# Products that nobody reads on TensorE in the routing stage of a mixer and mixture-of-experts block

### Which function is being tuned?

```python
h = x + concat(y_lru, y_att) @ w_out          # the mixer's output
hn2 = rms_norm(h, norm2_g)
p_group = softmax(hn2 @ w_rg + b_rg)          # 4 groups, the best one is taken
g_gate, g_idx = top_k(p_group, 1)
e_logits = einsum('td,gde->tge', hn2, w_re) + b_re
p_exp = softmax(e_logits of the chosen group) # 4 experts, the best two are taken
e_w, e_idx = top_k(p_exp, 2)
gates = g_gate * e_w / sum(e_w)
for e in range(16):
    hid = silu(hn2 @ w_g[e]) * (hn2 @ w_u[e])
    y = y + dense_gates[:, e] * (hid @ w_d[e])
out = h + y
```

### Which lines change?

A helper multiplies the 128x128 identity with itself in float32 into a given PSUM bank, as often as its argument says; no engine reads the result, and the bank is written anew (with start=True) before its next real use. It is called in six places of TensorE's program: 8 such products after the last logits but one (behind a wait for VectorE's reading of the projection), 3 between the last block's transposes and its logits, 24 behind these logits, 20 behind the prefix products, 4 ahead of the first wait for gathered rows, and 8 behind the transposes of these rows. Nothing else is changed.

```diff
+            def keep_busy(count, bank):
+
+                for _ in range(count):
+                    mm_(ps[:, bank, 0:P], ident[:], ident[:], start=True, stop=True)
+
@@
                 second_norm_transposed(b - 1)
                 projected(b, 1, (1,)).then_inc(op_done, 1)
                 logits(b - 1)
+            pe.wait_ge(h_ready, NB - 1)
+            keep_busy(8, 1)
             second_norm_transposed(NB - 1)
+            keep_busy(3, 1)
             logits(NB - 1)
+            keep_busy(24, 1)
 
             pe.wait_ge(mask_ready, 1)
             pe.wait_ge(h_ready, NB)
@@
             mm_(ps[:, 1, 0:NE], ones[:], mincl[:, :, NB - 1], start=True, stop=True).then_inc(prefix_done, 1)
 
+            keep_busy(20, 2)
             for n, (value, bank) in enumerate(((lfrm, 2), (lval, 3))):
@@
+            keep_busy(4, 4)
             pe.wait_ge(gathered, 16)
             rows_transposed()
+            keep_busy(8, 4)
+
             def product(j, banks, lhs, count):
```

### Where does the old version spend its time?

One profiled execution on the slowest core, in us unless ns is written; L12 is line 12 of the kernel. 1 busy time (PEld: TensorE's weight loads), 2 busy tenths in 40 slices (PEclk: granted clock), 3 DMA queues, 4 the chain that ended last, 5 costly groups with the idle time before them and its releaser, 6 DMA issues.

```text
span 1021.0 us, 13348 instructions
## 1 busy us (share of the span) xinstructions
PE 933.4 (91%) x4415; PEld 760.9 (75%) x4416; DVE 656.8 (64%) x868; ACT 506.8 (50%) x741; POOL 149.7 (15%) x169
## 2 busy tenths in 40 slices
PE   5999999997999886999975899999999999999983
PEld 4877767774878876888865688888888888888872
DVE  6654448886718999432327667767676777778651
ACT  7356554343127787342224264646465656665530
POOL 1000000111200115400000111212231212122221
PEclk9999999999999999899985899999999999999996
DMA  8111112347638710342342698897979696969712
GB/s 255 50 42 42 42 41 83 124 140 196 156 93 234 146 30 1 123 153 105 115 167 105 213 291 294 283 333 260 343 231 370 213 374 196 375 205 378 240 41 42
DMA packets 91397, 181.87 MB, mean 178 GB/s; under 512 B 12861, under 2 KB 33378, under 8 KB 91362
## 3 DMA queue, kind: packets, MB, share of 16 engines
q1 hardware_dynamic: 81602, 146.80, 42.6%
q0 software_dynamic: 9760, 34.61, 13.4%
HBM read 150.98 MB, written 30.41 MB: 178 GB/s over the span
## 4 chain that ended last, share of the span: by engine, by line
PE 79%; DVE 8%; ACT 6%; issue 4%; DMA 2%; POOL 0%; SPq 0%; DVEq 0%; ACTq 0%; POOLq 0%
PE ps L1522 39%; PE ps L1295 14%; PE ps L1390 9%; PE ps L1376 4%; PE ps L1506 2%; DVE pr L1051 2%; ACT pr L786 2%; PE ps L1456 1%; PE ps L1420 1%; DVE rt L993 1%; PE ps L1407 1%; PE ps L1529 1%; DMA qk_rows<-st_lo 1%; PE ps L1432 1%; DMA xs_a<-in_x 1%
## 5 line engine op out<-in xcount | busy, mean ns | idle before, releaser
L1211 DVE TENSOR_TENSOR wlo<-raw,whi 128x1024 fp32r<-128x1024 f32 x192 | 225.0, 1220 | 49.2 <-ACT whi L830 27.9
L830 ACT ACTIVATE whi<-raw 128x1024 fp32r<-128x1024 f32 x192 | 197.7, 1058 | 79.3 <-PE ps L1522 74.3
L1522 PE MATMUL ps<-whi,xTh 128*128 128x512 f32 x384 | 153.9, 401 | 4.8 <-DVE xTl L1217 4.8
L1522 PE MATMUL ps<-whi,xTl 128*128 128x512 f32 x384 | 152.0, 396 | 0.0
L1522 PE MATMUL ps<-wlo,xTh 128*128 128x512 f32 x384 | 151.0, 393 | 0.0
L1295 PE MATMUL ps<-hnTh,wih 128*128 128x512 f32 x256 | 108.9, 425 | 0.0
L1295 PE MATMUL ps<-hnTl,wih 128*128 128x512 f32 x256 | 101.6, 397 | 0.0
L1295 PE MATMUL ps<-hnTh,wil 128*128 128x512 f32 x256 | 101.5, 396 | 0.0
L1522 PEld LDWEIGHTS ps<-whi,xTh 128*128 128x128 f32 x384 | 72.6, 189 | 20.4 <-DVE xTl L1217 2.8
L1522 PEld LDWEIGHTS ps<-whi,xTl 128*128 128x128 f32 x384 | 72.7, 189 | 16.4
L1522 PEld LDWEIGHTS ps<-wlo,xTh 128*128 128x128 f32 x384 | 72.8, 190 | 15.8
(11 more groups left out here) (261 smaller groups left out, 1647.6 us busy)
## 6 DMA issues: line engine op xcount, KB each, us to landing
raw<-in_w_expert_gate SPq DMA_DIRECT2D x64, 512.0 KB, 5.9
raw<-in_w_expert_up SPq DMA_DIRECT2D x64, 512.0 KB, 6.0
raw<-in_w_expert_down SPq DMA_DIRECT2D x64, 512.0 KB, 8.2
wraw<-in_w_in SPq DMA_DIRECT2D x20, 512.0 KB, 4.5
qk_rows<-st_hi POOLq DMA_DIRECT2D x16, 256.0 KB, 2.4
qk_rows<-st_lo POOLq DMA_DIRECT2D x16, 256.0 KB, 3.2
qs<-qk_rows SPq DMA_DIRECT2D x8, 512.0 KB, 7.8
kh<-qk_rows SPq DMA_DIRECT2D x8, 512.0 KB, 9.8
```

Of the source, the lines that this page charges most:

```text
L830: A(whi[NC * j + c][:].rearrange("p k n -> p (k n)"), raw[:, j, c, :], ACT.Copy).then_inc(hi_ready[j], 1)
L1211: V.tensor_tensor(wlo[NC * j + c][:].rearrange("p k n -> p (k n)"), raw[:, j, c, :], whi[NC * j + c][:].rearrange("p k n -> p (k n)").bitc ...
L1522: last = mm_(ps[:, bank, :], lhs[a][:, n, :], rhs, start=(n == 0 and a == 0 and w is whi), stop=(n == (KD, KD, KE)[j] - 1 and a == 1))
```

### How long did it take before?

| | |
|---|---|
| median of 3 runs | 1022.98 us (1022.85 to 1024.27) |
| the profiled execution's own time | 1022.8 us |
| its span | 1021.0 us |
| TensorE busy | 933.4 us (91%) |
| VectorE busy | 656.8 us (64%) |
| ScalarE busy | 506.8 us (50%) |
| share of TensorE in the chain that ended last | 79% |
| mean granted clock of TensorE | 0.962 |

### What happened to the run time?

Change in run time: -0.28%.

The changed kernel took 1020.04 us (median of 6 runs, 1018.51 to 1020.48) against 1022.71 us before (median of 6, 1021.99 to 1024.27): a ratio of 0.9972, 95% interval 0.9961 to 0.9983, or 1.7 to 4.0 us faster. The forecast was 1017.0 us, 6.0 us faster.

What follows compares the result with a forecast made beforehand. The prediction took one chain of small steps through TensorE at half clock as the bound. A held clock gives 5.6 us and a fall inside the list products +0.4 us, 6.0 us in all: 1017.0 us, range 1013.2 to 1020.8 us.

Steps and rivals of the forecast that it cites:

- The clock can be held by these products: Last logits, the transposes before them and prefix products: at held 2.4 GHz they save 1.9, 0.7 and 0.7 us.
- The 24 and the 20 fit into their waits: Extra products behind last logits and prefix products: at full clock, 0.21 us each, they fit into TensorE's waits.
- The way to slower: Fillers fail to hold the clock, run 0.43 us each, overrun waits by 3.7 and 2.7 us: about 1031 us; slower: 0.05.
- The clock falls inside the list products: List products through row transposes: likeliest case, the clock falls inside the narrow list products, worth +0.4 us net.
- the 4 at 0.9 us: The 4 extra products behind the lists, ahead of the row transposes: cost at most 0.9 us at full clock.
- the two cases: Clock survives the list products: lists and row transposes save 3 us; falls at their start: fillers take back 1 to 2 us.
- four passages of the chain through TensorE: Last projection to first expert product: one chain of small steps sets the end, passing through TensorE four times.
- The first 48 expert products save 2.3 us: Start of the expert products: 13.51 us before, about 11.2 us at full clock, 2.3 us saved.
- The expert loop passes the gain on: Expert loop behind the chain: bound by TensorE, so it should pass on the gain, 6.0 us in all.

### Why was the prediction right in its direction and too large in its size?

The main cause: the early extra products (8 and 3 around the last transposes, 24 behind the last logits, 20 behind the prefix products) kept TensorE at 2.4 GHz through the last transposes, the last logits and the prefix products, and brought the lists' end forward by 3.0 us; with these early products alone the kernel took 1019.34 us against 1022.54 us before, and with the late ones alone (4 and 8 around the first row transposes) 1022.62 us. What the late ones won they gave back. The forecast was 6.0 us; the timed kernel gained 2.7 us.

- *The clock can be held by these products, and the last logits, transposes and prefix products then run about twice as fast, 3.3 us.* Right, a little too large: 1.56 to 1.11 us, 3.61 to 1.98 us, and 1.48 to 0.85 us, together 2.7 us. At the same full clock the logits took 1.69 us and the transposes 0.87 us in the dense run of the blocks before; the forecast took the logits from there and the transposes by halving. Here each stood behind a pause and took 0.3 us and 0.24 us longer, which is most of the 0.6 us.
- *The 24 and the 20 fit into their waits.* Right: 48 instructions took 5.60 us and 40 took 4.71 us at full clock, with 1.15 us and 1.24 us of idle time behind them (0.23 to 0.24 us for each product, where the forecast had 0.21 us), and none is on the chain that ended last. The way to slower, at 0.43 us each and 1031 us, did not come.
- *The clock falls inside the list products, and these, the fillers around the row transposes and the transposes come out 0.4 us to the good.* The fall came as forecast, at about 546 us, but the balance is the term that was mis-sized: 0.3 us won in the lists, 1.84 us lost between their end and the first expert product (7.56 us against 5.72 us), so −1.6 us instead of +0.4 us. The 4 products cost 2.07 us, as they ran at half clock, directly on the path: the rows had landed, and nothing ran beside them. At half clock they took 0.52 us each, where the forecast had 0.43 us. It priced the 4 at 0.9 us for a full clock and allowed 1 to 2 us for the half clock, and then counted a mixture of the two cases that did not occur. It also spoke of four passages of the chain through TensorE; there are five: transposes, logits, prefix products, lists and row transposes.
- *The first 48 expert products save 2.3 us.* Right: 13.51 to 11.30 us, 2.2 us, because the clock is back near 560 us, after some 4.5 us of extra products and row transposes without a pause; before, it came back near 568.8 us.
- *The expert loop passes the gain on.* This is the step that failed. The forecast took the loop's clock as given. TensorE idles about 2.4 us after the second row transposes, in both kernels, while ScalarE and VectorE split the rows. Before, no fall followed and the next 24 products took 5.80 us; in the changed kernel the clock fell behind that wait and they took 7.38 us (7.24 us in a second execution). That is 1.6 us lost, and with 8 more extra products in that wait, and nothing else changed, they took 5.80 us and the kernel 1017.63 us.

The sum: 2.1 (transposes, logits) + 0.6 (prefix) − 1.6 (lists to experts) + 2.2 (first experts) − 1.6 (second tile) = 1.7 us of gain by these rounded terms, 1.78 us by the stage's two lengths (69.52 and 67.74 us), at the edge of the 1.7 to 4.0 us that the timed runs allow. The remaining part of the measured 2.7 us lies outside the stage, in code that is the same, where executions differ by more than that: over the eight traces the stage began between 520.44 and 523.44 us, and the last 24 products of the kernel took 7.21 to 8.60 us. Whether the change has a part in these differences is not shown.

What remains open is why one and the same idle stretch has two outcomes. These traces show a fall behind it where the 4 and the 8 stood around the first row transposes (the changed kernel twice, and the kernel with the late groups alone) and none before, with the early groups alone, and without the 4. The kernel without the 4 took 1016.86 us, and in its trace 1.6 of the 2.7 us by which its stage was shorter than the changed kernel's is that the fall stayed out. All of that is consistent with a clock that is set again only at moments of its own, so that the place of the wait between them counts. The Trainium skill, page "TensorE: Matmul & The Clock Gate", section "What's actually happening", says that the monitor behind this clock watches a free-running window of activity, which does not restart with the kernel. By that rule, a shift of the same wait could decide the outcome; the traces agree in that 2.4 us of idle time was followed by a granted clock of 0.50 in three of them and by 1.00 in three others, but no run here moved the wait alone, so it is not shown.

### What carries over to other kernels?

Keeping TensorE fed pays only on the steps whose time the clock sets and which are on the path; count those steps one by one, and put the extra products where a wait is surely longer than they are at the half clock. Do not put them where the next wait is already over: 4 products ahead of rows that had already landed stood on the path for 2.07 us. Without them the first expert product came 0.9 us earlier, and the kernel was 2.6 us faster, in good part because the clock then did not fall behind the next wait. After moving the moment at which the clock comes back, look at the next short waits behind it, since a wait that was harmless may now cost a fall. A longer wait was left empty here: TensorE idles about 4.4 us ahead of the kernel's last 24 products, and these took 7.21 to 8.60 us where the 24 products ahead of that wait took 5.54 us. By these numbers a held clock there would be worth 1.7 to 3.1 us, an estimate that no run tested.

### What did the runs show of the hardware?

- A wait of 2.4 us with a dense run ahead of it cost the full clock for more than 3 us: TensorE was idle from 573.7 us, the changed kernel's granted clock stayed at 1.00 to near 576.9 us, and then was 0.50 until near 580.3 us, though TensorE was busy again from 576.15 us. The stretches of 1 us:

```profile
574.00:575.00 1.00, 0.00 (x0) 0.00 (x0) 0.22 (x1) 0.75 (x1) 0.31 (x1) 1.00 0.00 0
575.00:576.00 1.00, 0.00 (x0) 0.00 (x0) 1.00 (x1) 0.00 (x0) 0.65 (x1) 1.00 0.00 0
576.00:577.00 1.00, 0.85 (x3) 0.69 (x4) 0.01 (x1) 0.00 (x0) 0.00 (x0) 0.92 0.65 94
577.00:578.00 1.00, 1.00 (x4) 0.78 (x3) 0.00 (x0) 0.00 (x0) 0.00 (x0) 0.50 0.88 328
...
580.00:581.00 1.00, 1.00 (x5) 0.86 (x4) 0.86 (x1) 0.20 (x1) 0.00 (x0) 0.87 0.00 0
```

- A busy TensorE did not always win its clock back: 7.05 us of the narrow list products without a pause stayed at half clock in the changed kernel, and 8.76 us of them before.
- A wait of 4.4 us ahead of the last 24 products was followed by half clock in all eight traces. In the changed kernel (start, duration, what; the row ahead of the wait and the row behind it):

```profile
983.71 5.54 PE ps L1535 x24
...
994.10 8.56 PE ps L1535 x24
```
